# Opening of a two-branch layer: scale blocks first, all eight x heads of the other half unshifted, the shift added as a constant per channel

**Profiler page.** The page is one execution under the profiler, slowest core; times in us unless marked ns, Lnnn a source line. Parts: engine busy times, 40 slices in busy tenths (PEclk is TensorE's granted clock), DMA queues, the critical chain, the costliest instruction groups (busy, mean ns, idle before and its releaser), DMA issues.

```text
span 2039.5 us, 37760 instructions; the slowest of 8 cores (2029.6 to 2039.5 us)
## 1 busy us (share of the span) xinstructions
PE 1931.8 (95%) x12778; PEld 1175.3 (58%) x12778; DVE 1352.0 (66%) x2244; ACT 869.7 (43%) x1518; POOL 128.4 (6%) x243
## 2 busy tenths in 40 slices
PE   6676889999999999999999999999999999999997
PEld 5563445556475556566666666665555666666666
DVE  2454899897712448797667667669776666666676
ACT  3336987877511122352352342433541442432554
POOL 0001110010000000000000000000000000000000
PEclk9886899999999999999999999999999999999998
DMA  9999696776879888566566666667688666666665
GB/s 228 253 204 152 106 152 110 117 122 109 135 130 181 181 196 184 115 113 123 111 120 116 112 124 111 118 120 162 138 186 184 129 118 119 112 122 111 117 115 155
DMA packets 56683, 286.04 MB, mean 140 GB/s; under 512 B 5936, under 2 KB 16304, under 8 KB 30128
## 3 DMA queue, kind: packets, MB, share of 16 engines
q0 software_dynamic: 34416, 224.15, 64.0%
q1 hardware_dynamic: 22080, 59.48, 8.4%
HBM read 488.85 MB, written 18.89 MB: 249 GB/s over the span
## 4 chain that ended last, share of the span: by engine, by line
PE 84%; DMA 6%; DVE 5%; issue 2%; ACT 2%; DVEq 0%; ACTq 0%; SPq 0%; POOL 0%; POOLq 0%
PE ps L814 52%; PE ps L549 12%; PE ps L803 8%; PE ps L686 4%; DMA w_ff<-w_ff 3%; PE ps L609 2%; DMA xso<-x_own 2%; PE ps L886 1%; DMA xso<-x_oth 1%; PE ps L567 1%; DVE oxc L1406 1%; PE ps L924 1%; PE ps L677 1%; DMA w_ada<-w_ada 1%; DVE OMH L1439 1%
## 5 line engine op out<-in xcount | busy, mean ns | idle before, releaser
L1220 ACT ACTIVATE ps<-ps 128x384 f32<-128x384 f32 x366 | 173.9, 475 | 499.4 <-PE ps L814 499.0
L814 PE MATMUL ps<-h2T,w_ff 128*128 128x384 bf16 x1488 | 263.9, 326 | 3.5 <-DMA w_ff<-w_ff 2.5
L814 PE MATMUL ps<-aT,w_ff 128*128 128x384 bf16 x1408 | 250.4, 327 | 3.1 <-DMA w_ff<-w_ff 3.1
L814 PEld LDWEIGHTS ps<-h2T,w_ff 128*128 128x128 bf16 x1488 | 145.1, 98 | 101.2 <-issue 5.7
L814 PEld LDWEIGHTS ps<-aT,w_ff 128*128 128x128 bf16 x1408 | 137.7, 98 | 95.5 <-issue 5.1
L1779 DVE SCALAR_TENSOR_TENSOR xA<-ps,modT,xA 128x384 f32<-128x384 f32 (+2 forms) x244 | 118.9, 509 | 96.6 <-PE ps L814 49.1
L814 PE MATMUL ps<-h2S,wS 128*128 128x384 bf16 x992 | 181.5, 326 | 0.0
L814 PE MATMUL ps<-aS,wS 128*128 128x384 bf16 x960 | 176.5, 327 | 0.0
L1754 DVE TENSOR_TENSOR ps<-ps,rest 128x384 f32<-128x384 f32 x124 | 70.0, 566 | 110.7 <-PE ps L814 73.8
L1203 ACT ACTIVATE aT<-ps 128x384 bf16<-128x384 f32 x256 | 124.5, 489 | 37.0 <-DVE ps L1747 24.9
L1931 POOL DMA_DIRECT2D w_ff<-w_ff x128 | 67.6, 528 | 1128.7 <-PE ps L814 1024.2
(11 more groups left out here) (201 smaller groups left out, 3074.4 us busy)
## 6 DMA issues: line engine op xcount, KB each, us to landing
w_ff<-w_ff POOLq DMA_DIRECT2D x128, 1024.0 KB, 8.9
w_ada<-w_ada POOLq DMA_DIRECT2D x48, 1024.0 KB, 15.4
w_out<-w_out POOLq DMA_DIRECT2D x16, 1024.0 KB, 11.1
xso<-x_own SPq DMA_DIRECT2D x6, 2048.0 KB, 21.0
xso<-x_oth SPq DMA_DIRECT2D x4, 2048.0 KB, 25.4
xA<-x_res SPq DMA_DIRECT2D x16, 384.0 KB, 9.8
xB<-x_res SPq DMA_DIRECT2D x16, 384.0 KB, 9.2
x1s<-xB SPq DMA_DIRECT2D x16, 384.0 KB, 6.0
```

The costliest lines, as they stand in the source:

```text
L814: i = E.matmul(ps(b, HALF), lhsT=aop(x, an)[:, k, :], rhs=bop(x, bn, k), start=first and k == 0, stop=k == 7, skip_group_check=not first)
L1220: i = E.activation(out=ps(b, HALF), in_=ps(bank_of(x, frm), HALF), func=AF.Identity)
```

**Starting point.**

- median of 3: 2037.28 us (2033.79 to 2201.74)
- profiled execution: 2041.11 us, span of its slowest core 2039.5 us
- PE busy: 1931.8 us (95%)
- DVE busy: 1352.0 us (66%)
- ACT busy: 869.7 us (43%)
- granted TensorE clock, mean per core: 0.971 to 0.973

**Task.**

```python
shift1, scale1, gate1, shift2, scale2, gate2 = _modulation(cond, p['w_ada'], p['b_ada'])   # silu(c) @ w_ada + b_ada
h = _rmsnorm(x, p['norm1_g']) * (1.0 + scale1) + shift1
proj = h @ p['w_in']                                   # (B, L, D_IN)
y_rg = proj[..., :D_RG]
x_rg = proj[..., D_RG:2 * D_RG]
uv = jax.nn.gelu(proj[..., 2 * D_RG:])
xc = _centred_dwconv(x_rg, p['conv_w'], p['conv_b'])   # out[t] = b + sum_k w[k] * x[t + k - 2], zero padded
# per direction, on xc: r, i = sigmoid(block_diag(xc)); a = exp(-8 r softplus(-lam));
#   h_t = a_t h_{t-1} + sqrt(1 - a^2) (i xc)_t
rg_out = jax.nn.gelu(y_rg) * (hf + hb)
ch_out = _chunk_sgu(uv[..., :D_CH], uv[..., D_CH:], p['sgu_w'], p['sgu_b'], n_chunks)
mix = jnp.concatenate([rg_out, ch_out], axis=-1) @ p['w_out']
x = x + gate1 * mix                                    # then a second modulated norm and the MLP
```

**Change tried.** In the opening only the eight scale blocks are computed, and `hTo` is scaled without shift. After the last x group the x products of heads 0 and 1 are finished, and those of heads 2 to 7 follow at once, with weights loaded outside the ring into x buffers that have come free; ScalarE evicts and VectorE convolves all eight heads into eight buffers. The eight shift blocks are multiplied in between and behind. Small products of all eight x weights with the shift (16 per head) give one number per channel, `sgm`; times the sum of the four taps (`kap`) it is added to the convolved head, with other coefficients for the last three tokens, ahead of the cast and the gates. Buffers of gates and gate weights move, modulation blocks of later stages are spread otherwise, and the first own x tiles come one head earlier.

```diff
-OPEN_MODS = (0, 1, 1, 1, 1, 1, 1, 1, 2, 2)
-LATE_MODS = (1, 2, 1, 1, 1, 1, 1, 0)
+OPEN_MODS = (0, 1, 1, 1, 1, 1, 1, 1, 1, 0)
+LATE_MODS = (1, 1, 1, 2, 1, 2, 1, 1)
+OWN_MODS = (2, 2, 2, 2, 2, 2, 1, 1)
...
+    wxe = {h: at(o_, [128, 16, 128], BF16, "w_xe") for h, o_ in
+           zip(range(2, 8), (CH, CH + 4096, CH + 8192, CH + 12288, X16, X16 + 4096))}
...
-    open_mods = [(v, k) for k in range(8) for v in (1, 0)]
+    open_mods = [(1, k) for k in range(8)]
     open_at = [open_mods[sum(OPEN_MODS[:i]):sum(OPEN_MODS[:i + 1])] for i in range(10)]
-    open_rest = open_mods[sum(OPEN_MODS):]
+    shift_after = {3: 0, 4: 1, 5: 2, 6: 3}
 
     def known_chunks(blocks):
-        return max([2 * k + 2 for v, k in blocks if v == 0], default=0)
+        return max([2 * k + 2 for v, k in blocks], default=0)
...
-        for v, k in open_rest:
-            mod_block(v, k)
-            x_progress(known_chunks(seen))
-            seen.append((v, k))
...
-                    i = E.matmul(ps(xb[h, t], n_), lhsT=wx[h][:, c, :], rhs=hTo[:, c, a:a + n_], start=False, stop=c == 15)
+                    i = E.matmul(ps(xb[h, t], n_), lhsT=wx[h][:, c, :], rhs=hTo[:, c, a:a + n_], start=c == 0, stop=c == 15)
...
+        def shift_products(part):
+            lo, hi = ((0, 12), (12, 16))[part]
+            if part == 0:
+                open_bank(4, "shift")
+            E.wait_ge(shb_done.h, shb_done.at(hi // 2 - 1))
+            for h in range(8):
+                w = wx[h] if h < 2 else wxe[h]
+                p = ps(4)[:, 16 * part + 2 * h:16 * part + 2 * h + 2]
+                for c in range(lo, hi):
+                    i = E.matmul(p, lhsT=w[:, c, :], rhs=shb[:, 2 * c:2 * c + 2], start=c == lo, stop=c == hi - 1)
+            if part == 1:
+                i.then_inc(bk.full[4], 1)
+                for h in range(2):
+                    leave_at_bank(("xo", h), 4)
+
+        for h in range(2, 8):
+            E.wait_ge(wxe_in[h], 16)
+            for t, (a, n_) in enumerate(XT):
+                b = open_bank((h % 2) * 2 + t, "xo", h, t)
+                product(b, lambda c: wxe[h][:, c, :], lambda c: hTo[:, c, a:a + n_], n_).then_inc(bk.full[b], 1)
+            b = open_bank(4 + h % 2, "xo", h, 2)
+            product(b, lambda c: wxe[h][:, c, :], lambda c: hTo[:, c, 1024:1026], 2).then_inc(bk.full[b], 1)
+            if h in shift_after:
+                mod_block(0, shift_after[h])
+        mod_block(0, 4)
+        mod_block(0, 5)
+        shift_products(0)
+        mod_block(0, 6)
+        mod_block(0, 7)
+        shift_products(1)
...
-        oth_x(2, (2, 0, 1))
         oth_te(0)
-        oth_x(3)
         oth_te(1)
         xw = None
         for h in range(8):
             if h + 2 < 8:
                 oth_te(h + 2)
-            if h + 4 < 8:
-                oth_x(h + 4)
-            if h == 2:
+            if h == 1:
                 xw = take(("x", 0))
                 E.wait_ge(own_scaled.h, own_scaled.at(15))
-            if 2 <= h < 5:
-                b = own_tile("x", 0, h - 2, xw)
-            if h == 4:
+            if 1 <= h < 4:
+                b = own_tile("x", 0, h - 1, xw)
...
-        oth_ev(0)
-        oth_ev(1)
-        oth_ev(2)
+        for h in range(8):
+            oth_ev(h)
+            if h in shift_after:
+                k = shift_after[h]
+                scale_own(2 * k, 2 * k + 2)
+        scale_own(8, 14)
         oth_te(0)
-        oth_ev(3)
         oth_te(1)
         oth_sqrt(0)
-        scale_own(scaled, 16)
+        scale_own(14, 16)
         for h in range(8):
             if h + 2 < 8:
                 oth_te(h + 2)
             if h + 1 < 8:
                 oth_sqrt(h + 1)
-            if h + 4 < 8:
-                oth_ev(h + 4)
-            if 2 <= h < 5:
-                own_xt(0, h - 2)
+            if 1 <= h < 4:
+                own_xt(0, h - 1)
...
+            if v == 0:
+                E.tensor_scalar(out=shb[:, 4 * k:4 * k + 4], in0=modT[:, 4 * k:4 * k + 4], scalar1=1.0, scalar2=None,
+                                op0=ALU.mult).then_inc(shb_done.h, shb_done.up(k))
...
-                E.tensor_scalar(out=hTo[:, c, :], in0=hTo[:, c, :], scalar1=ec(s1, 0, c, 1), scalar2=ec(modT, 0, c, 1),
-                                op0=ALU.mult, op1=ALU.add).then_inc(oth_scaled.h, oth_scaled.up(c))
+                E.tensor_scalar(out=hTo[:, c, :], in0=hTo[:, c, :], scalar1=ec(s1, 0, c, 1), scalar2=None,
+                                op0=ALU.mult).then_inc(oth_scaled.h, oth_scaled.up(c))
...
-            if h >= 2:
-                E.wait_ge(opre.h, opre.at(h - 2, "i"))
-            conv(oxc[h % 2][:, :], x, 0, 1024, "CONVWO", h, oxc_done)
+            if h == 4:
+                E.wait_ge(xn_done.h, xn_done.at(9, 8))
+            conv(oxc[h][:, :], x, 0, 1024, "CONVWO", h, oxc_done)
+
+        def shift_in():
+            b, u = bk.of("shift")
+            E.wait_ge(bk.full[b], u)
+            E.wait_ge(oxc_done.h, oxc_done.at(7, "both"))
+            part = [strided(ps(b)[:, 16 * i + 1:16 * i + 2], [[2, 8]]) for i in range(2)]
+            E.tensor_scalar(out=sgm[:, :], in0=part[0], scalar1=1.0, scalar2=None, op0=ALU.mult).then_inc(sgm_done.h, sgm_done.up("a"))
+            E.wait_ge(sgm_done.h, sgm_done.at("a"))
+            E.tensor_tensor(out=sgm[:, :], in0=part[1], in1=sgm[:, :], op=ALU.add).then_inc(bk.free[b], 1)
+            E.wait_ge(bk.free[b], u)
+            E.wait_ge(coef_set.h, coef_set.at("sum"))
+            E.tensor_tensor(out=kap[:, :], in0=sgm[:, :], in1=w4[:, :], op=ALU.mult).then_inc(sgm_done.h, sgm_done.up("k"))
+
+        def shift_edges():
+            b_ = both[:, :].rearrange("p (h c) -> p h c", c=2)
+            E.tensor_tensor(out=b_, in0=b_, in1=lastbc(sgm[:, :], 2), op=ALU.add).then_inc(sgm_done.h, sgm_done.up("both"))
+
+        def oth_fix(h):
+            x = oxc[h]
+            E.wait_ge(sgm_done.h, sgm_done.at("k"))
             E.wait_ge(oxc_done.h, oxc_done.at(h, 3))
+            E.tensor_scalar(out=x[:, 0:1021], in0=x[:, 0:1021], scalar1=kap[:, h:h + 1], scalar2=None,
+                            op0=ALU.add).then_inc(oxc_done.h, oxc_done.up(h, "most"))
+            E.scalar_tensor_tensor(out=x[:, 1021:1024], in0=sptmp[:, 3 * h:3 * h + 3], scalar=sgm[:, h:h + 1], in1=x[:, 1021:1024],
+                                   op0=ALU.mult, op1=ALU.add).then_inc(oxc_done.h, oxc_done.up(h, "end"))
+            E.wait_ge(oxc_done.h, oxc_done.at(h, "end"))
             if h >= 1:
                 b, u = bk.of("og", h - 1, 1, 1)
                 E.wait_ge(bk.full[b], u)
-            E.tensor_scalar(out=oxb[:, :], in0=oxc[h % 2][:, :], scalar1=1.0, scalar2=None, op0=ALU.mult).then_inc(oxc_done.h, oxc_done.up(h, "cast"))
+            E.tensor_scalar(out=oxb[:, :], in0=x[:, :], scalar1=1.0, scalar2=None, op0=ALU.mult).then_inc(oxc_done.h, oxc_done.up(h, "cast"))
...
-        oth_conv(0)
-        oth_conv(1)
+        for h in range(8):
+            oth_conv(h)
+            if h in shift_after:
+                mod_add(0, shift_after[h])
+        for k in range(4, 8):
+            mod_add(0, k)
+        shift_in()
+        oth_fix(0)
+        oth_fix(1)
+        shift_edges()
+        for b_ in (uxr, uxc[0], uxc[1]):
+            clear(b_, "uxr")
         oth_pre(0)
-        oth_conv(2)
+        oth_fix(2)
         for h in range(5):
             oth_scan(h)
             oth_pre(h + 1)
-            oth_conv(h + 3)
-            if h == 2:
-                for b_ in (uxr, uxc[0], uxc[1]):
-                    clear(b_, "uxr")
+            oth_fix(h + 3)
+            if h == 3:
+                own_conv(0)
+                own_cast(0)
...
+        def wxe_load(h):
+            E.wait_ge(xn_done.h, xn_done.at(7 if h < 6 else 8, 8))
+            E.dma_start(out=wxe[h][:, :, :].rearrange("p a b -> p (a b)"), in_=w_x[h]).then_inc(wxe_in[h], 16)
+
         for key in ring.order if ring else ():
             load(key)
+            if key == ("ada", 1, 7):
+                for h in range(2, 6):
+                    wxe_load(h)
+            if key == ("ada", 0, 0):
+                for h in range(6, 8):
+                    wxe_load(h)
             if key == ("ada", 0, 7):
+                b, u = bk.of("xo", 7, 2)
+                E.wait_ge(bk.full[b], u)
```

More of the change, by code:

```diff
@@ L36 @@
 ORD = (3, 4, 5, 6, 7, 0, 1, 2)
-OPEN_MODS = (0, 1, 1, 1, 1, 1, 1, 1, 2, 2)
-LATE_MODS = (1, 2, 1, 1, 1, 1, 1, 0)
+OPEN_MODS = (0, 1, 1, 1, 1, 1, 1, 1, 1, 0)
+LATE_MODS = (1, 1, 1, 2, 1, 2, 1, 1)
+OWN_MODS = (2, 2, 2, 2, 2, 2, 1, 1)
 V_FIRST = (range(0, 2), (2,), (3,), (4,), (5,))
-GOW_AFTER = (("ada", 2, 5), ("ada", 3, 3), ("ada", 3, 5), ("ada", 3, 7), ("ada", 4, 1), ("y", 6), ("y", 7))
+GOW_AFTER = (("ada", 2, 5), ("ada", 3, 5), ("ada", 3, 7), ("ada", 4, 1), ("ada", 4, 3), ("y", 6), ("y", 7))
 class Sig:
@@ L215, in emit @@
     st_t = pers([128, 32], F32, "st_t")
+    shb = pers([128, 32], BF16, "shb")
+    sgm = pers([128, 8], F32, "sgm")
+    kap = pers([128, 8], F32, "kap")
```

(93 more changed lines are left out.)

**Predicted.** Bounds: DMA until about 135 us, then the last shift blocks, VectorE from first gate tanh to first y product, then TensorE. The 94 us stretch becomes about 74, gates start near 210; net saving 18: 2037 - 18 = 2019 us, range 1998 to 2043.

**After the run.** The edit cost 0.73% of the run time.

The changed kernel takes 2051.74 us (median; 2050.44 and 2050.55 the two lowest) against 2036.06 us before: ratio 1.0073, 95% interval 1.0059 to 1.0087. It is slower by some 15 us. (The medians count all runs; ratios are of undisturbed runs, in which no half of the chip ran at a lower clock.)

What follows compares the result with a forecast made beforehand.

Steps and rivals of the forecast that it cites:

- The start of the gates would hardly move: Opening up to the first gate tanh: put at 210 us, perhaps 5 us sooner, against 208.86 us before.
- the same sum: Whole kernel: first tanh at 210 us, then a stretch of about 74 us instead of 94; net saving 18 us.
- The last x group comes forward by 10 us or so: Opening: three fewer modulation blocks before the last x group may bring it forward by 10 us or so.
- The last shift block comes late: Before the gates: the ring holds few blocks, so it is requested only after head 7 and takes 10 us or more.
- The route to slower that was written down: Before the gates: last shift blocks arrive one after another behind six heads, gates start near 245 us, kernel takes 2053 us.
- The stretch from the first gate tanh to the own y products shrinks from 94 to 74 us: Gates of the other half, paced by VectorE: net 15 us removed, gaps and ScalarE's relief give some 5 more.
- The terms: First tanh to own y: five convolutions of 4.7 us removed, 23 us of VectorE; constants and ends added, 8 us in all.
- What is won before the own products survives to the end: From the first y product on: TensorE is full, so time won before it should survive to the end.
- The range: Whole kernel: 1998 to 2043 us around 2019 us; chance 0.86 within 2%, 0.04 slower by over 2%.

**Why the prediction was wrong.**

The main cause: in the changed opening VectorE and ScalarE work in lock-step, and with two more orderings it costs more than the change gains. With the scaling of the own chunks moved behind the next eviction, the gates start 8.3 us sooner; with the own head's convolution at its old place and head 2's gate buffers apart as well, the kernel takes 0.9975 of the time before (interval 0.9961 to 0.9989) where the change as made takes 1.0073 (1.0059 to 1.0087). Times below are means over the cores of one profiled execution where nothing else is said; the gates start with ScalarE's first gate tanh.

- **The start of the gates would hardly move: wrong, the first step that failed.** It was put at 210 us, from 208.86 us before. That number was misread: the row of the chain is the second head's tanh; the first head's was at 201.5 us on that core and at 200.1 in the mean. Read rightly, the same sum (gates from 210 us, then 102 less 20 us) would have saved 10 us before the own products and not 18. Changed, the gates start at 221.0. Of the 20.9 us, 8.3 are the lock-step: VectorE added a shift block only after the convolution of a head, ScalarE scaled two own chunks (3.8 us) with it before it evicted the next head, and VectorE could not convolve before that. Heads 4 to 7 took 10.4 us each where heads 0 to 3 took 5.0. The convolution and the x products had been in the sum, as loads of engines and not as a circle through two of them; the scaling of the own chunks and its place ahead of the eviction had been left out. The Trainium skill, Perfetto Trace Analysis, section "Tensor Engine Instruction (MATMUL, LD_WEIGHTS)", says in passing that ScalarE and VectorE are strict FIFO; the trace agrees: ScalarE idled 30.2 us in five waits for shift blocks with evictions behind them in its order, and 3.5 us once the scaling stood behind the next eviction.
- **The last x group comes forward by 10 us or so: right.** Its last square root on ScalarE started at 139.8 us instead of 152.2.
- **The last shift block comes late: right, and nearly at its price.** It was said that the ring would ask for it only behind the other half's heads, and that it would take 10 us or more. With the scaling moved it was asked for at 193.7 us, 1.4 us behind the last x product of the other half; its own products ended at 206.0 and the gates started at 212.8, close to the 210 forecast but 12.7 us later than before the change. New ahead of that block are six x weights of 512 KB. At the 173 GB/s of 150 to 200 us these 3.1 MB are 18 us of transfer, an estimate of the size of the 12.7 us which stay; it was not isolated. Asking for five of the eight blocks one head sooner made the start 6.1 us later (the last one was asked for only 1.8 us sooner), with the DMA engines at a share of 1.00. The route to slower that was written down came to 2053 us, close to the 2051.7 measured, and that is luck: it had the gates start near 245 us and still counted the 20 us saved behind them; they started at 221.0 and nothing of the 20 us came.
- **The stretch from the first gate tanh to the own y products shrinks from 94 to 74 us: wrong.** It went from 102.0 to 100.5. The terms were right (convolution 4.7 us, constant 0.75), and the steady spacing of two heads' tanh did fall, from 11.5 to 12.4 us (core 0, heads 3 to 6) to 9.14. But then ScalarE paces, 24.6 of 25 us busy: with the three places mended and the constant left out the spacing is still 9.14 us. And two things at the ends of the steady part gave the gain back: the own head's convolution, put ahead of the last heads, 6.0 us, and head 2's tanh, waiting for buffers that overlap the convolved heads, 2.7 us. Head to head, the tanh of core 0 stood 6.8, 12.3, 9.9, 11.5, 12.4, 12.4 and 10.9 us apart before, and 4.8, 14.9, 8.7, 9.1, 9.1, 9.1 and 17.2 in the changed kernel. Both waits stood in the diff.
- **What is won before the own products survives to the end: wrong in size.** It was a loss of 19.4 us there, and 10.9 us in the mean span at the end. 1.9 us of what came back are two modulation blocks that the changed kernel had multiplied earlier. Most of the rest goes with the clock: from 350 to 550 us the granted clock was 0.95 to 0.97 in the profiled execution before and is 1.00 in the changed kernel's, after a stretch (200 to 300 us) in which TensorE worked 45 to 51 us of 100 instead of 85 to 88. By estimate that is 7.5 us, less 1.2 us that TensorE idled more. Whether the kernel before has the lower clock in its other executions is open.
- **The range** ended at 2043 us, and the measured 2051.7 lies above it, because only one way to slower was thought through. That the time would stay within 2%, at a chance of 0.86, came true.

ScalarE's 9.14 us hold two table loads of 1.28 us each. The Trainium skill, ScalarE: Activation LUTs, "What ACT_TABLE_LOAD costs", gives about 1283 ns for the load and about 1380 ns more for a drain, and the section "Table sets: the hidden batching unit" says that exp followed by sqrt is a switch of sets. The trace agrees on the load, 1.28 us, and on the switch, with a load ahead of each square root and one behind it. It differs on the drain: on either side of a load the next ACTIVATE stands within 0.1 us, so a switch cost 1.3 us here.

**What to carry to other kernels.**

When work is spread over two in-order engines, write the order of both side by side for one turn and look for a circle: an item put ahead of another's input is paid for by both engines, however small its load. Where the pacing engine is relieved, the gain ends at the next one (here the spacing fell from 12 to 9.1 us, though VectorE had only some 7.3 us of work in it), so take the second engine's busy share from the same window before summing. And read every landmark from the timeline of an engine, not from a chain of waits, which leaves out the first of a kind when something else was later. Last, run the changed kernel again beside its variants: the kernel before alone moved by some 5 us from one set of runs to the next.

**What the runs showed of the hardware.**

TensorE's clock after a stretch with less work: in the profiled execution of the kernel before, with TensorE 85 to 88% busy from 200 to 300 us at a clock of 0.91 to 0.95, the clock from 350 to 550 us was 0.95 to 0.97 on all eight cores; in the changed kernel, with the scaling moved, and with all three edits (45 to 66% busy at 0.62 to 0.77) it was 1.00 on all eight, though TensorE was as full as before there (192 to 197 of 200 us). That one follows from the other was not tested, and there is one profiled execution of each: other executions of the kernel before, beside the experiments, had a mean granted clock of 0.976 where the profiled one had 0.972, which by estimate is what it would have had without the low stretch. That stretch is worth some 7.5 us, half of what the whole change moved.
